# Modulation blocks in pairs, a rebuilt first stage, and one feed-forward loop written out

**Profiler page.** The page is one execution under the profiler, slowest core; times in us unless marked ns, Lnnn a source line. Parts: engine busy times, 40 slices in busy tenths (PEclk is TensorE's granted clock), DMA queues, the critical chain, the costliest instruction groups (busy, mean ns, idle before and its releaser), DMA issues.

```text
span 4046.4 us, 58676 instructions
## 1 busy us (share of the span) xinstructions
PE 3876.2 (96%) x20712; PEld 3280.3 (81%) x20712; DVE 1945.4 (48%) x3188; ACT 1484.2 (37%) x2434; POOL 1740.1 (43%) x2109
## 2 busy tenths in 40 slices
PE   7999899999989899999999999999999999999998
PEld 6888799999978778887777788788767777887887
DVE  5566552332457753246547522522565575235225
ACT  3222231111256632225546533322355565333222
POOL 2122133333311056666533354566555323555665
PEclk9999999999989999999999999999999999999999
DMA  4444211211100022222121232222211212322222
GB/s 178 152 136 140 100 53 63 66 64 62 58 32 22 11 86 95 98 94 73 53 73 53 68 99 89 78 94 98 83 63 52 69 58 64 103 85 78 98 93 99
DMA packets 92553, 327.23 MB, mean 81 GB/s; under 512 B 10304, under 2 KB 12608, under 8 KB 92352
## 3 DMA queue, kind: packets, MB, share of 16 engines
q1 hardware_dynamic: 90736, 322.57, 24.0%
q10 hardware_dynamic: 1616, 1.90, 0.2%
HBM read 322.33 MB, written 2.10 MB: 80 GB/s over the span
## 4 chain that ended last, share of the span: by engine, by line
issue 43%; PE 29%; POOL 23%; DVE 4%; ACT 1%; POOLq 0%; DMA 0%; DVEq 0%; SPq 0%
POOL Wl L276 22%; PE psum L1279 9%; PE psum L1280 9%; PE psum L1281 9%; PE psum L1441 1%; POOL stage L312 1%; PE psum L1319 0%; DVE hand L2234 0%; DVE S L2234 0%; POOLq L283 0%; DVE Ph L2243 0%; PE psum L1483 0%; DVE Pl L2483 0%; PE psum L1336 0%; PE psum L1326 0%
## 5 line engine op out<-in xcount | busy, mean ns | idle before, releaser
L276 POOL TENSOR_TENSOR Wl<-raw,Wh 128x256 fp32r<-128x256 f32 x2032 | 1621.9, 829 | 2259.6 <-ACT Wh L443 2259.6
L443 ACT ACTIVATE Wh<-raw 128x1024 fp32r<-128x1024 f32 x508 | 537.8, 1059 | 1593.2 <-PE psum L1281 1575.0
L1279 PE MATMUL psum<-Hh,Wh 128*128 128x512 f32 (+2 forms) x2728 | 1030.1, 378 | 39.5 <-DVEq L2277 12.7
L1280 PE MATMUL psum<-Hl,Wh 128*128 128x512 f32 (+2 forms) x2728 | 1011.7, 371 | 0.0
L1281 PE MATMUL psum<-Hh,Wl 128*128 128x512 f32 (+2 forms) x2728 | 1011.3, 371 | 0.0
L1279 PE MATMUL psum<-Gh,Wh 128*128 128x512 f32 (+3 forms) x2032 | 747.5, 368 | 12.5 <-DVE Gl L2970 4.6
L1281 PE MATMUL psum<-Gh,Wl 128*128 128x512 f32 (+3 forms) x2032 | 743.1, 366 | 0.0
L1280 PE MATMUL psum<-Gl,Wh 128*128 128x512 f32 (+3 forms) x2032 | 742.9, 366 | 0.0
L1279 PEld LDWEIGHTS psum<-Hh,Wh 128*128 128x128 f32 x2728 | 521.7, 191 | 139.9 <-issue 48.6
L1281 PEld LDWEIGHTS psum<-Hh,Wl 128*128 128x128 f32 x2728 | 520.7, 191 | 69.0
L1280 PEld LDWEIGHTS psum<-Hl,Wh 128*128 128x128 f32 x2728 | 521.9, 191 | 64.9 <-issue 0.7
(11 more groups left out here) (369 smaller groups left out, 4462.5 us busy)
## 6 DMA issues: line engine op xcount, KB each, us to landing
raw<-in_wstream SPq DMA_DIRECT2D x508, 512.0 KB, 3.4
stage<-in_ada SPq DMA_DIRECT2D x80, 512.0 KB, 4.5
M<-in_ada SPq DMA_DIRECT2D x16, 512.0 KB, 5.9
X<-in_xT SPq DMA_DIRECT2D x4, 512.0 KB, 9.3
out<-X SPq DMA_DIRECT2D x8, 256.0 KB, 2.0
X<-in_ctxT SPq DMA_DIRECT2D x4, 256.0 KB, 8.9
M<-in_memT ACTq DMA_DIRECT2D x1, 1024.0 KB, 5.7
M<-in_axial ACTq DMA_DIRECT2D x1, 512.0 KB, 3.7
```

The lines of the kernel that those rows point to most:

```text
L276: pool.tensor_tensor(Wl[:, s, c], raw[:, s, c], Wh[:, s, c].bitcast(F32), ALU.subtract).then_inc(v["w_low"], 1)
L443: act.activation(Wh[:, s], raw[:, s], ACT.Copy).then_inc(v["w_high"], 1)
L1279: pe.matmul(dst, a[0], b[0], start=first, stop=False)
L1280: pe.matmul(dst, a[0], b[1], start=False, stop=False)
```

**Old kernel.**

| | before |
|---|---|
| median of 3 runs | 4052.19 us (4046.33 to 4053.62) |
| profiled execution | 4048.33 us, span 4046.4 us |
| mean granted TensorE clock | 0.979 |
| TensorE matmul busy | 3876.2 us, 96% |
| VectorE busy | 1945.4 us, 48% |
| GpSimd busy | 1740.1 us, 43% |
| ScalarE busy | 1484.2 us, 37% |
| TensorE busy in the windows 620 to 630, 750 to 770 and 880 to 900 us (first feed-forward) | 10.00 us in each 10, 59 or 60 matmuls |

**Computes.**

```python
silu_c, silu_cc = jax.nn.silu(c), jax.nn.silu(c_ctx)
for layer in range(DEPTH):                       # 2 layers
    mod_x = jnp.split((silu_c  @ ada_w[layer] + ada_b[layer])[:, None, :], 6, axis=-1)
    mod_c = jnp.split((silu_cc @ ada_w[layer] + ada_b[layer])[None, None, :], 6, axis=-1)
    hx = rms_norm(x,   norm1_g[layer]) * (1 + mod_x[1]) + mod_x[0]
    hc = rms_norm(s_c, norm1_g[layer]) * (1 + mod_c[1]) + mod_c[0]
    ...                                          # mixer, then the residual with mod[2]
    x = x + mod_x[5] * sqrelu_mlp(rms_norm(x, norm2_g[layer]) * (1 + mod_x[4]) + mod_x[3], ...)
    ...                                          # the same for s_c, but not in the last layer
```

**Change tried.** Two modulation blocks now go into the same 128 columns of a bank, the first in row groups 0 and 1, the second in 2 and 3, with four accumulated products each; one matmul against `groups_to_pairs` makes all four columns. Both blocks of a pair must have landed before its first product, and both slots are released by its last one. In the first stage, pairs 4 and 7 use `tab` as a slot beside `M`, the copies of the sums go to ScalarE, odd tiles are squared by VectorE and even ones by ScalarE, one add joins them, and TensorE accumulates the sums over the tiles. The products of pair 2 stand behind the spread of the roots, and the clearing of `tab` stands behind the last low part. The three trips of the first feed-forward's loop are written out on TensorE; the other engines keep their loop.

```diff
+FIRST_ADA = (("M", 0, None), ("M", 2, None), ("M", 0, 0), ("M", 2, 1), ("tab", 0, None), ("M", 0, 2), ("M", 2, 3), ("tab", 0, 4))
+def first_ada(v, q):
+    name, at, _ = FIRST_ADA[q]
+    return [v[name][:, i * WORDS:(i + 1) * WORDS] for i in (at, at + 1)]
+def first_square_of(v, k):
+    return v["stage"].rearrange("p s c -> p (s c)")[:, TOK * (k % 4):TOK * (k % 4 + 1)]
...
 # SyncE, first 16 blocks
-                if n >= 4:
-                    sp.wait_ge(*ada_read[n - 4])
-                s = n % 4
-                sp.dma_start(M[:, s * WORDS:(s + 1) * WORDS], a["ada"][n, :, :]).then_inc(ada_landed[s], 16)
+                read_pair = FIRST_ADA[n // 2][2]
+                if read_pair is not None:
+                    sp.wait_ge(first_ada_done, 2 * read_pair + 1)
+                sp.dma_start(first_ada(names, n // 2)[n % 2], a["ada"][n, :, :]).then_inc(ada_landed[n // 2], 16)
...
 # ScalarE
-        for k in range(KT):
-            if k % 2 == 0:
-                act.wait_ge(v["x_landed"][k // 2], 32)
-            squares(k, ALL_SEGS)
+        def first_sum(q):
+            act.wait_ge(v["first_ada_done"], 2 * q + 1)
+            act.activation(v["ada_sum"][:, q % 2, 0:P], psum[:, 6, 0:P], ACT.Copy).then_inc(v["ada_summed"], 1)
+        for q in range(2):
+            first_sum(q)
+        for j in range(KT // 2):
+            act.wait_ge(v["x_landed"][j], 32)
+            if j >= 2:
+                act.wait_ge(v["pair_summed"], j - 1)
+            act.activation(first_square_of(v, 2 * j), X[:, 2 * j, :], ACT.Square).then_inc(v["first_squared"], 1)
...
         for k in range(KT):
...
+            if k < KT - 2:
+                first_sum(k + 2)
             act.wait_ge(for_act, wants.next())
...
 # TensorE
-            with loop(3, 16 * n, 16, KT * n):
+            def back_and_hidden():
                 back(segs)
                 for m in range(KT):
                     project_block(H, segs)
+            if n == 2:
+                tiles.at = 0
+                pe.sem_inc(v["loops_entered"], 1)
+                for _ in range(3):
+                    back_and_hidden()
+                tiles.at = 0
+            else:
+                with loop(3, 16 * n, 16, KT * n):
+                    back_and_hidden()
+                repeated[0] += 2 * 16
             back(segs, beside)
-            repeated[0] += 2 * 16
...
-        def ada_block(b, j, w):
-            w = w.rearrange("p (k m) -> p k m", m=P)
-            for k in range(KT):
-                rows = slice(32 * (k % 4), 32 * (k % 4) + 32)
-                mm = pe.matmul(psum[rows, b, j * P:(j + 1) * P], silu[:, k, :], w[:, k, :], start=k < 4, stop=k >= 4)
+        def ada_pair(b, ws):
+            ws = [w.rearrange("p (k m) -> p k m", m=P) for w in ws]
+            for i in range(KT // 2):
+                for g in range(4):
+                    rows, k = slice(32 * g, 32 * g + 32), 4 * (g % 2) + i
+                    mm = pe.matmul(psum[rows, b, 0:P], silu[:, k, :], ws[g // 2][:, k, :], start=i == 0, stop=i == KT // 2 - 1)
             return mm
...
         def ada_products(q):
             b = tiles.take(pe)
-            for j in range(2):
-                s = (2 * q + j) % ADA_SLOTS
+            slots = [(2 * q + j) % ADA_SLOTS for j in range(2)]
+            for s in slots:
                 pe.wait_ge(v["stage_landed"][s], stage_landed[s].next(16))
-                mm = ada_block(b, j, v["stage"][:, s])
-                if j == 0:
-                    mm.then_inc(v["ada_used"], 1)
...
+            ada_pair(b, [v["stage"][:, s] for s in slots]).then_inc(v["tile_done"], 1)
+            v["ada_read"] += 2 * [(v["tile_done"], tiles.at)]
         def ada_columns(q):
             b = tiles.take(pe)
             pe.wait_ge(v["ada_summed"], summed.next())
-            for j in range(2):
-                mm = pe.matmul(psum[:, b, 2 * j:2 * j + 2], ada_sum[:, q % 2, j * P:(j + 1) * P], v["groups_to_rows"],
-                               start=True, stop=True)
-            mm.then_inc(v["tile_done"], 1)
+            pe.matmul(psum[:, b, 0:4], ada_sum[:, q % 2, 0:P], v["groups_to_pairs"],
+                      start=True, stop=True).then_inc(v["tile_done"], 1)
...
-        wait_ready()
-        square_columns(tiles.take(pe), ALL_SEGS)[0].then_inc(v["tile_done"], 1)
+        b = tiles.take(pe)
+        for j in range(KT // 2):
+            wait_ready()
+            for i in range(TOK // P):
+                mm = pe.matmul(psum[:, b, i:i + 1], first_square_of(v, 2 * j)[:, i * P:(i + 1) * P], ones[:, 0:1],
+                               start=j == 0 and i == 0, stop=j == KT // 2 - 1 and i == TOK // P - 1)
+            if j < KT // 2 - 1:
+                mm.then_inc(v["pair_summed"], 1)
+        mm.then_inc(v["tile_done"], 1)
+        spread_roots(ALL_SEGS)
         first_products(2)
-        spread_roots(ALL_SEGS)
         first_columns(2)
...
         for q in range(3, KT):
             first_products(q)
-            if q > 3:
-                gate_products(q - 4)
+            gate_products(q - 3)
             first_columns(q)
...
 # VectorE
-        do(dve.memset(tab[0:36, 0:2 * TOK], 0.0))
...
-            cp(v["ada_sum"][:, q % 2, :], psum[:, b, 0:2 * P])
+            cp(v["ada_sum"][:, q % 2, 0:P], psum[:, b, 0:P])
...
+        def first_square(k):
+            dve.wait_ge(v["x_landed"][k // 2], 32)
+            tt(first_square_of(v, k), X[:, k, :], X[:, k, :], ALU.mult)
+        def first_pair(j):
+            dve.wait_ge(v["first_squared"], 1 + j)
+            x, y_ = first_square_of(v, 2 * j), first_square_of(v, 2 * j + 1)
+            tt(x, x, y_, ALU.add)
+            for_pe()
...
-        for q in range(2):
-            first_sum(q)
-            first_keep(q)
-        for k in range(KT):
-            if k % 2 == 0:
-                dve.wait_ge(v["x_landed"][k // 2], 32)
-            add_squares(k, ALL_SEGS)
-        for_pe()
+        first_keep(0)
+        first_square(1)
+        first_pair(0)
+        first_square(3)
+        first_keep(1)
+        first_pair(1)
+        for j in range(2, KT // 2):
+            first_square(2 * j + 1)
+            first_pair(j)
...
-        first_sum(2)
...
         first_scaled(0)
-        first_keep(2)
         first_scaled(1)
-        for q in range(3, KT):
-            first_sum(q)
-            first_low(q - 3)
-            first_scaled(q - 1)
-            first_keep(q)
-        first_scaled(KT - 1)
-        for k in range(KT - 3, KT):
+        for k in range(2, KT):
+            first_low(k - 2)
+            first_keep(k)
+            first_scaled(k)
+        for k in range(KT - 2, KT):
             first_low(k)
+        do(dve.memset(tab[0:36, 0:2 * TOK], 0.0))
...
 # constants: to_pairs is 1 at rows 64 * (c // 2) + c % 2 and 32 further, of column c
```

More of the change, by code:

```diff
@@ L32 @@
 ALPHA = (2 * 2) ** 0.25
-CONST_COLS = 6 * P + 4
+CONST_COLS = 6 * P + 8
 ADA_BLOCKS = 2 * 6 * KT
@@ L162, in build @@
         ident, ones, bones, rot0, rot1, rot2 = (const[:, i * P:(i + 1) * P] for i in range(6))
-        groups_to_rows, heads_to_rows = const[:, 6 * P:6 * P + 2], const[:, 6 * P:6 * P + 4]
+        groups_to_pairs, heads_to_rows = const[:, 6 * P + 4:6 * P + 8], const[:, 6 * P:6 * P + 4]
         vec = sb("vec", [P, NVEC])
@@ L189, in build @@
         masks_loaded = sem("masks_loaded")
-        ada_landed = [sem(f"ada_landed{s}") for s in range(4)]
+        ada_landed = [sem(f"ada_landed{q}") for q in range(KT)]
+        first_kept, first_squared, pair_summed = sem("first_kept"), sem("first_squared"), sem("pair_summed")
         stage_landed = [sem(f"stage_landed{s}") for s in range(ADA_SLOTS)]
-        ada_used, ada_summed = sem("ada_used"), sem("ada_summed")
+        ada_summed = sem("ada_summed")
         x_final, loops_entered = sem("x_final"), sem("loops_entered")
@@ L227, in _ @@
                     sp.dma_start(raw[:, s], a["wstream"][s, :, :]).then_inc(w_landed[s], 16)
-                if n >= 4:
-                    sp.wait_ge(*ada_read[n - 4])
-                s = n % 4
-                sp.dma_start(M[:, s * WORDS:(s + 1) * WORDS], a["ada"][n, :, :]).then_inc(ada_landed[s], 16)
-            sp.wait_ge(*ada_read[ADA_FIRST - 1])
+                read_pair = FIRST_ADA[n // 2][2]
+                if read_pair is not None:
+                    sp.wait_ge(first_ada_done, 2 * read_pair + 1)
+                sp.dma_start(first_ada(names, n // 2)[n % 2], a["ada"][n, :, :]).then_inc(ada_landed[n // 2], 16)
+            sp.wait_ge(first_ada_done, 2 * 6 + 1)
             sp.dma_start(M[:, 3072:3328], a["masks"]).then_inc(masks_loaded, 16)
@@ L337 @@
 ML_BESIDE, ML_BEHIND = {0: (0, 2), 1: (0, 2, 4)}, {0: 1, 1: 1}
-ML_GIVEN = 1 + 2 * 8 + 1 + 2
+ML_GIVEN = 1 + 1 + 2
 ML_KEYS = {0: ((0, "f"), (1, "fb"), (0, "b")), 1: tuple((kt, "fb") for kt in range(6))}
@@ L1432, in _ @@
         silu, ada_sum = v["silu"], v["ada_sum"]
-        ada_landed, stage_landed = [Count() for _ in range(4)], [Count() for _ in range(ADA_SLOTS)]
```

(67 more changed lines are left out.)

**Outcome.** The kernel now needs 0.5% less time.

The changed kernel takes 4030.29 us (median of 5 runs, 4027.52 to 4030.76); the kernel before, run beside it, takes 4051.86 us (4046.33 to 4053.62). The ratio is 0.995 with a 95% interval of 0.9939 to 0.996: 21.6 us faster. The two profiled executions stand closer, with spans of 4046.4 and 4029.0 us, 17.4 us apart, because the profiled execution of before was one of its quicker ones (4048.33 us) and that of after the slowest of its five (4030.76 us).

A forecast was written before the change was run, and what follows sets the result against it. The prediction took TensorE to bound the kernel, at 96% of the span, except at the start, where VectorE sets the pace. First stage 8 us plus column step 9 us: 4052 minus 17 is 4035 us, range 4024 to 4045.

The forecast's parts named there:

- First stage: Start of the kernel, before the mixer: squares shared by two engines, sums on TensorE, copies on ScalarE; net 8 us gained.
- Its first term: In the first stage: the first scaled tile starts near 28 us instead of 33.38, 5 us earlier.
- moving the modulation copy to ScalarE shortens VectorE's round per tile, which gives 3 to 4 us more: In the first stage's scaled tiles: VectorE's round per tile gets shorter without the copy, 3 to 4 us more gained.
- The clearing of the table: End of the first stage: table clear behind the last low part, about half hidden beside TensorE's last gate products.
- Column step: Modulation pairs in the mixer's heads: column passes halve, 40 pairs times 0.25 us give 10 us, taken as 9.
- Loop written out: First feed-forward's loop on TensorE: TensorE was busy 10.00 of 10 us around its edges, so nothing gained.
- The strongest way to slower: Heads: a pair waits for two blocks; 0.7 us on each of 40 pairs would cost 28 us, ending at 4063 us.

**Why the prediction was right, and where it was not.**

The forecast was 4035 us, 17 us faster, in a range of 4024 to 4045 us: 8 us from the rebuilt first stage, 9 us from half as many small column matmuls in the heads, nothing from the loop written out. Measured were 4030.29 us, 21.6 us faster than the kernel before (ratio 0.995, 0.9939 to 0.996).

The main cause of the gain is that TensorE, busy for 94% of the stretch with the mixer's heads, lost 80 column passes there. With these passes put back and all else as changed, the kernel took 4042.26 us, 12.0 us more. The second cause is the first stage, which hands over to the mixer 5.3 us earlier: the first matmul of the head values starts at 56.38 instead of 61.65 us (by the traces of four kernels with the new first stage, 4.9 to 6.8 us). About 4 us of the 21.6 us are not isolated by any run. In the two profiled executions, a step of that size (from 14 to 17.7 us of lead) falls in the second mixer, where the same matmuls ran with one stretch of 3.4 us at 1.2 GHz instead of three; the changed kernel with its loop put back shows the same step (17.2 to 20.8 us). Why the stretches are fewer there was not tried.

- First stage, forecast at 8 us: 5.3 us. Its first term, 5 us, was that the first scaled tile would start near 28 us. It started at 27.85 us, but with 256 of its 768 columns; the whole tile was ready 4.3 us earlier than before (30.2 instead of 34.5 us), as the rest waited for the spread of the roots. The step that failed is "moving the modulation copy to ScalarE shortens VectorE's round per tile, which gives 3 to 4 us more". From the third to the eighth scaled tile the round is shorter, 3.1 instead of 3.4 us, which is 1.4 us over five rounds. But the first tiles give more than that back: ScalarE's program puts the copy of pair 2 ahead of the shift of the first tile, and it waited 4.42 us there for products that now stand behind the spread, more than 1 us of it with the tile ready. From the start of the first scaled tile to that of the third the changed kernel takes 6.8 us where the old one took 4.4; VectorE stands idle in it for 1.23 us until the rest of the spread is there and for 1.41 us until that late shift is done. The pair that left the front of the spread was moved onto another engine's path and not off the path. This is read from the traces; no run moved the copy behind the shift.
- The clearing of the table, counted as half hidden, is fully hidden: it ends at 55.49 us, before the last gate product.
- Column step, forecast at 10 us by passes and taken as 9: right in its mechanism and a little small in size. By the groups of TensorE the passes fell from 20.4 to 11.5 us, 8.9 us; putting them back cost 12.0 us. The excess goes with the clock, in part at least: in the heads (102 to 490 us) the trace with the passes put back has 34 us at 1.2 GHz and the changed one 20.5 us.
- Loop written out, forecast at nothing: right as far as the runs show. Alone it took 4051.07 us against 4051.51 us before, and the changed kernel with its loop put back took 4033.02 us (4026.86 to 4035.25).
- The strongest way to slower, blocks that land too late for a pair: it did not happen. TensorE waited 0.3 us in all for a block in the heads. That estimate took 4 us between two pairs, which holds for the closest ones only: the 40 pairs of the changed kernel start from 98.6 to 454.9 us, 9.1 us apart in the mean and 5.5 us at the closest, and a block lands in 4.4 us.

What the forecast did not see at all is that its terms do not stand alone. The heads' pairs without the rest took 4052.12 us and the first stage without the rest 4049.21 us, neither different from the kernel before by the intervals of their runs. Each gain was there in the trace when the first feed-forward began (8.4 and 9.7 us), and all or most of it was lost at the ends of that loop's trips (the first is then 5.1 us behind, the second 2.9 us ahead), because the number of TensorE instructions ahead of the loop had changed and its body of 1628 instructions no longer stayed on the engine: 18 and 19 instruction packets in 740 to 1020 us instead of none, and 4.7 to 5.2 us for the branch back instead of 0.2 us. Moving the loop by 70 instructions in the first of these two kernels ended the reloads. The changed kernel cannot lose there, as it has no such loop on TensorE; with the loop put back it happens to lie well, too. The sum of the forecast held because neither the kernel before nor the changed one pays this price, which the forecast had not weighed: that part was luck. So is how near the total came, since the first stage gave 2.7 us less than its term, the columns 3 us more than theirs, and some 4 us came where nothing was forecast.

**What to carry to other kernels.**

Count the passes on the engine that is full: two tiny matmuls joined into one, 40 times, gave more than the whole rebuild of the first stage. When a copy goes to another engine, look at what stands behind it in that engine's program, since a wait moves with it. And where parts of a change are timed alone, look for a loop whose body nearly fills what its engine keeps: a few instructions more or less anywhere ahead of it can take away or fake time (7 and 13 us here), and the instruction queue's row and the duration of the branch tell it.

**What the runs showed of the hardware that was not expected.**

A loop of 1628 TensorE instructions ran its second and third trip with no or one instruction packet, or was fetched again for each of them, depending on its place alone: 136 packets of the instruction queue on the pages of the kernel before, of the changed kernel with its loop, and of the heads' pairs alone with the loop moved by 70 instructions; 154 on those of the kernel before with the heads' pairs alone changed and with the first stage alone changed. The row with the heads' pairs alone is

```profile
q8 instruction: 154, 2.52, 0.3%
```

The branch back to the start of the body then took 4.7 to 5.2 us instead of 0.2 us. At a trip's end this left gaps of 2.4 and 1.6 us on TensorE (heads' pairs alone) or one of 2.1 to 2.6 us (first stage alone). With the heads' pairs alone, 6.8 us at 1.2 GHz began within the first gap, and each trip end cost 6.6 to 6.8 us in all; with the first stage alone it cost 2.9 us, and 3.9 us where 3.4 us at 1.2 GHz came with it. The Trainium skill, "Runtime: NRT & Kernel Launch", section "Instruction fetch mechanics", gives TensorE 128 KiB for instructions, refilled in blocks of 16 KiB (256 instructions). The packets here are 16 KB (2.52 MB over 154). By these figures of the Trainium skill the store holds eight blocks, which is an estimate; in the runs a trip that lies across 7 stayed and one across 8 was fetched again. That a trip must lie across 7 blocks at most is worked out from the counts of instructions ahead and fits all five kernels that kept the loop, two of them forecast before they ran; the offset of the blocks themselves was not measured.
